# The half split of a small expert's hidden activations, divided between ScalarE and VectorE

## Chip, cores and metric

The kernel runs on one core of a Trainium2 chip. The metric is the device time of one execution in microseconds (us); three executions gave a median of 1910.41 us. The profile comes from one further execution.

## What is computed

The reference runs a stack of eight layers on 256 tokens of 1024 float32 features. Only the last layer matters here, a mixture of eight experts with a gated feed-forward (3584 hidden features), two experts per token:

```python
def moe_swiglu(h, w_router, w_gate, w_up, w_down):
    xf = h.reshape(T, D)                       # T = 256, D = 1024
    logits = (xf @ w_router).astype(jnp.float32)
    top_logits, top_idx = lax.top_k(logits, TOP_K)   # TOP_K = 2 of 8 experts
    gates = jax.nn.softmax(top_logits, axis=-1)
    ...
    def expert_block(args):
        tok, e = args
        xb = xf[tok]
        hb = jax.nn.silu(xb @ w_gate[e]) * (xb @ w_up[e])
        return hb @ w_down[e]
```

## The kernel before

**Splitting.** TensorE multiplies in a reduced float32 format here. To keep full precision every operand is carried as two parts, `high` (a rounded copy) and `low` (the difference to the original), and a product is the sum of high x high, low x high and high x low. The weights come from memory in granules of 1 MB (128 x 2048 floats). SyncE issues their loads into a ring of six `raw` buffers; ScalarE copies a granule to `high` (L1080), VectorE subtracts to get `low` (L1083), both into a ring of three slots (`SPLIT`). So granule n can be split only when TensorE has finished granule n-3, and the load of granule n+6 is issued when the low part of n is written.

**Order.** The experts are sorted by their number of tokens. The three largest ("big", `t` 0 to 2) use up to 128 token slots, the five others (`spot.pairs`, `t` 3 to 7) use 64. A small expert puts the high parts of its 64 tokens in the first 64 stationary columns and the low parts in the other 64, so one pass does what takes two in a big expert: a granule is 8 matmuls of 512 columns instead of 12. The work of an expert is cut into seven steps j of 512 hidden features. The order inside a step is written out in `round_order`: gate j, down j-2, turn j-1, up j. Gate, up and down use two granules each, so a step has six. A turn transposes the hidden activations, so that down can use them as the stationary operand. In `moe_order` the steps of the big experts are laid between those of the small ones by a count of granules; the last expert (`t` 7) has none beside it. Each engine runs through this one list in its own program, and within an engine everything runs in the written order.

**Where a split stands.** On ScalarE and VectorE, `split_upto` puts the splits ahead of the list's items. At item gate j (granules n and n+1) it has already put the split of n+3 there, since that one needs only that TensorE is through with n, the first half of the same item. At an item down both of its granules count that way, so three more splits stand between VectorE's own work at gate j and the down that follows it at once.

**The hidden activations of a small expert.** At turn j TensorE adds the two stacked halves of gate and up and transposes them into one bank (L3921), ScalarE applies silu to the gate half (L4001, tile `turned`), VectorE multiplies by the up half into `whole` (L4151). Then VectorE makes the two parts in `pair_hidden`: it copies `whole` to the high part (L4153) and subtracts for the low part (L4155), with a semaphore wait ahead of each. In the trace `pair_hidden` is named `hT_low`, `turned` and `whole` are `arena`. The same names stand on the matmuls: `hT_low` is the operand of a small expert's down, `hT_high` that of its gate and up, `yT_high` and `yT_low` those of a big expert. The low part's instruction also releases the turn's bank, and TensorE waits for that release ahead of down j. ScalarE takes the results of gate and up out of their banks (L3993).

**Names.** Gate j, turn j and down j are the items of the list; "the first half" is the first granule of an item.

Of the kernel before, what the change touches and what calls it, by code (L numbers as in the profile page):

```python
# [381 lines left out]
HALF = SLOTS // 2  # L382
# [360 lines left out]
class Core:  # L743


    def __init__(self, nc, ctx, w, consts, const_at, out, banks, plan):
# [9 lines left out]
        def sem(name):  # L756
            return ctx.enter_context(nc.semaphore(name))
# [167 lines left out]
        self.stack_ready = sem("stack_ready")  # L925
        self.last_placed = sem("last_placed")
        self.rows_added = [sem("rows_added_whole"), sem("rows_added_pairs")]
        self.hidden_whole = sem("hidden_whole")
        self.hidden_high = sem("hidden_high")
        self.places_cleared = sem("places_cleared")  # L930
        self.places_written = sem("places_written")
        self.places_back = sem("places_back")
# [2540 lines left out]
def hidden_halves(b, i):  # L3473

    pairs = b.pair_hidden[:, i % 2, :].rearrange("p (c n) -> p c n", c=4)
    return pairs[:, :, 0:HALF], pairs[:, :, HALF:]


def four_halves(a):
    return a.rearrange("p (c n) -> p c n", c=4)  # L3480
# [402 lines left out]
def step_tensor(k, pe, b, spot, kind, j, n):  # L3883

    name, more = spot.name(kind, j), spot.more
    if kind in ("gate", "up"):
        for half in range(2):
            pe.wait_ge(k.high_ready, granule_number(k, n + half, spot.r) + 1)
            if kind == "gate" and j == 0:
                k.wait_released(pe, ("moe", "first", half) if spot.t == 0 else spot.name("gather", half), more)  # L3890
            if half == 0:
                k.take(pe, name, more)
            w, out, chunks = expert_parts(k, n + half, 4), k.bank(name), slice(4 * half, 4 * half + 4)
            high = b.pair_tokens[:, chunks, :] if spot.pairs else b.tokens.high[:, chunks, :]
            one_pass(pe, out, high, w.high, half == 0, False)
            if not spot.pairs:
                one_pass(pe, out, b.tokens.low[:, chunks, :], w.high, False, False)
            pe.wait_ge(k.low_ready, granule_number(k, n + half, spot.r) + 1)
            last = one_pass(pe, out, high, w.low, False, half == 1)
            if half == 0:  # L3900
                last.then_inc(k.half_done, 1)
        k.fill(last, name)
        return 2
    if kind == "unplace":
        if spot.r is None:
            pe.wait_ge(k.last_placed, 2 * TILES)
        k.take(pe, name, more)
        for tile in range(TILES):
            last = pe.transpose(k.bank(name)[:, P * tile:P * (tile + 1)], b.placed[:, tile, :], k.ident)
        k.fill(last, name)  # L3910
    if kind == "turn":

        k.wait_released(pe, spot.name("up", j), more)
        k.take(pe, name, more)
        if spot.pairs:
            if spot.turn == 0 and j == 0:
                pe.wait_ge(k.stack_ready, 1)
            for m, rows in enumerate((b.silu[1], b.hidden[1])):
                for c in range(4):
                    at = 4 * HALF * m + HALF * c  # L3920
                    last = pe.matmul(k.bank(name)[:, at:at + HALF], rows[:, j % 2, P * c:P * (c + 1)], b.stack, start=True, stop=True)  # L3921
        else:
            for c in range(4):
                last = pe.transpose(k.bank(name)[:, P * c:P * (c + 1)], b.hidden[0][:, j % 2, P * c:P * (c + 1)], k.ident)
        k.fill(last, name)
    if kind == "gather":
        if j == 0:
            pe.wait_ge(k.gathered[spot.pairs], 16 * (spot.turn + spot.pairs))
        turn_rows(k, pe, b.rows[spot.pairs], name, j, HALF if spot.pairs else P)
    if kind == "join":  # L3930
        k.wait_released(pe, spot.name("expert", j))
        k.take(pe, name)
        k.fill(pe.matmul(k.bank(name)[0:HALF, :], b.stack, b.unjoined[:, 512 * j:512 * (j + 1)], start=True, stop=True), name)
    if kind in DOWN:
        k.wait_released(pe, spot.name("turn", j), more)
        for m, half in enumerate(DOWN[kind]):
            start, stop = j == 0 and half == 0, j == FF_STEPS - 1 and half == 1
            pe.wait_ge(k.high_ready, granule_number(k, n + m, spot.r) + 1)
            w = expert_parts(k, n + m, 2)
            cols = slice(2 * P * half, 2 * P * (half + 1))  # L3940
            if spot.pairs:
                high = b.pair_hidden[:, j % 2, cols].rearrange("p (c n) -> p c n", c=2)
            else:
                hidden = b.hiddenT[:, j % 2, cols].rearrange("p (c n) -> p c n", c=2)
                high = hidden.high
            for q in range(2):
                out, part = spot.name("expert", q), w[:, :, 512 * q:512 * (q + 1)]
                if start:
                    k.take(pe, out, spot.more_late)
                one_pass(pe, k.bank(out), high, part.high, start, False)  # L3950
                if not spot.pairs:
                    one_pass(pe, k.bank(out), hidden.low, part.high, False, False)
            pe.wait_ge(k.low_ready, granule_number(k, n + m, spot.r) + 1)
            for q in range(2):
                out, part = spot.name("expert", q), w[:, :, 512 * q:512 * (q + 1)]
                last = one_pass(pe, k.bank(out), high, part.low, False, stop)
                if stop:
                    k.fill(last, out)
            if not stop:
                last.then_inc(k.half_done, 1)  # L3960
        return len(DOWN[kind])
    return 0
# [8 lines left out]
def moe_scalar(k, act):  # L3971
# [8 lines left out]
    def step(spot, kind, j):  # L3980
# [7 lines left out]
        if kind in ("gate", "up") and spot.pairs:  # L3988
            if j >= 2:
                k.wait_filled(act, spot.name("turn", j - 2))  # L3990
            k.wait_filled(act, name)
            rows = {"gate": b.silu, "up": b.hidden}[kind][1]
            k.release(act.activation(rows[:, j % 2, :], k.bank(name), ACT.Copy), name)  # L3993
        if kind == "turn" and not spot.pairs:
            k.wait_filled(act, name, more)
            act.activation(b.hiddenT.high[:, j % 2, :], k.bank(name), ACT.Copy).then_inc(k.part_ready, 1)
# [54 lines left out]
def moe_vector(k, v):  # L4051
# [71 lines left out]
    def scatter(spot, weight, i):  # L4123
# [3 lines left out]
        part = k.x[:, tile, 512 * half:512 * (half + 1)]  # L4127
        k.release(v.scalar_tensor_tensor(part, k.bank(name), weight, part, ALU.mult, ALU.add), name)

    def step(spot, kind, j):  # L4130
        name, more, more_parts = spot.name(kind, j), spot.more, spot.more_parts
        if kind == "up" and not spot.pairs:
            k.wait_filled(v, name, more)
            k.wait_released(v, spot.name("gate", j), more)
            if j >= 2:
                k.wait_filled(v, spot.name("turn", j - 2), more)
            k.release(v.tensor_tensor(b.hidden[0][:, j % 2, :], k.bank(name), b.silu[0][:, j % 2, :], ALU.mult), name)
        if kind == "up" and spot.t == LAST:
            if j == 0:
                v.wait_ge(k.lists_ready, 1)  # L4140
                count_work()
            elif j <= 4:
                list_work(2 * j - 2, 2 * j)
        if kind == "unplace":
            k.wait_filled(v, name, more)
            k.release(v.tensor_copy(b.unplaced, k.bank(name)[:, 0:TILES * P].rearrange("p (t q) -> p t q", t=TILES)), name)
        if kind == "turn" and spot.pairs:
            k.wait_part(v, name)
            turn = FF_STEPS * spot.turn + j
            whole, (high, low) = b.whole[:, j % 2, :], hidden_halves(b, j)  # L4150
            v.tensor_tensor(whole, k.bank(name)[:, 4 * HALF:], b.turned[:, j % 2, :], ALU.mult).then_inc(k.hidden_whole, 1)  # L4151
            v.wait_ge(k.hidden_whole, turn + 1)
            v.tensor_copy(high, four_halves(whole)).then_inc(k.hidden_high, 1)  # L4153
            v.wait_ge(k.hidden_high, turn + 1)
            k.release(v.tensor_tensor(low, four_halves(whole), high.bitcast(F32), ALU.subtract), name)  # L4155
        if kind == "turn" and not spot.pairs:
            k.wait_part(v, name, more_parts)
            k.release(v.tensor_tensor(b.hiddenT.low[:, j % 2, :], k.bank(name), b.hiddenT.high[:, j % 2, :].bitcast(F32),
                                      ALU.subtract), name)
        if kind == "gather":  # L4160
            rows_vector(k, v, b, name, j, 0, 0, spot.pairs)
# [181 lines left out]
```

## Time and profile before

| | |
|---|---|
| median of three executions | 1910.41 us (1908.32 to 1912.75) |
| the profiled execution | 1907.68 us, its span 1905.7 us |
| TensorE (PE) busy in the span | 1791.5 us, 94% |
| VectorE (DVE) busy | 1516.1 us, 80% |
| ScalarE (ACT) busy | 1233.1 us, 65% |
| weights of the experts, loads | 336 of 1 MB |

The expert layer fills the span from about 1010 us on. The first small expert's turns come some 100 us later. A row of a group has the engine, the line in the kernel, the operation, its tiles as out<-in, and the count; "[0.53 <-DVE low L1083]" says that the engine idled for 0.53 us and what ended that. A busy TensorE is one with a matmul in flight; its ends are modelled and overlap the next start by about 0.16 us.

### The profile page before, as it was taken

What the parts mean: (1) busy time and instruction counts of PE and PEld (TensorE: products, weight loads), DVE (VectorE), ACT (ScalarE), POOL (GpSimd) and SP (SyncE); (2) the same over time, 40 slices, a digit from 0 to 9 for tenths busy, and PEclk for the clock granted to TensorE, in tenths of its full rate; (3) what the DMA queues carried; (4) which work ended last, traced back from release to release, by engine and by line L of the source; (5) the groups of instructions that cost most, each with busy time, mean ns of one, the idle gap of its engine ahead of it and who ended that gap; (6) DMA issues with size and microseconds to landing.
All of it is one profiled execution on the core that took longest, in us unless ns stands there. A gap on an engine that the chain in (4) does not pass through costs nothing.

```text
span 1905.7 us, 23751 instructions
## 1 busy us (share of the span) xinstructions
PE 1791.5 (94%) x8754; PEld 1483.8 (78%) x8754; DVE 1516.1 (80%) x1806; ACT 1233.1 (65%) x1454; POOL 226.0 (12%) x286
## 2 busy tenths in 40 slices
PE   8989998899989899999998999989989999999887
PEld 6867877678878788888887787778877787788665
DVE  7775996858667655454787899989998999899898
ACT  5562135755664453444667688878878888788776
POOL 4113301405011000000007500010000000000000
PEclk9999999999999999999999999999999999999999
DMA  9422335314416245555157999999999999999996
GB/s 355 164 89 82 118 109 184 133 67 177 155 45 221 89 177 180 195 180 196 67 221 281 372 412 420 409 402 410 421 421 377 410 421 412 410 421 421 373 419 279
DMA packets 73624, 509.67 MB, mean 267 GB/s; under 512 B 9296, under 2 KB 9312, under 8 KB 13600
## 3 DMA queue, kind: packets, MB, share of 16 engines
q1 hardware_dynamic: 70736, 498.88, 66.3%
q0 software_dynamic: 2768, 9.21, 1.7%
q8 instruction: 72, 1.18, 0.2%
q14 instruction: 48, 0.39, 0.1%
HBM read 501.77 MB, written 6.32 MB: 267 GB/s over the span
## 4 chain that ended last, share of the span: by engine, by line
PE 47%; DVE 28%; DMA 9%; ACT 8%; issue 4%; POOL 3%; SPq 0%; DVEq 0%; ACTq 0%; POOLq 0%
PE psum L1129 21%; DVE low L1083 18%; DMA raw<-in_moe_weights 8%; PE psum L1523 6%; PE psum L1530 6%; PE psum L1537 6%; ACT high L1080 5%; DVE arena L2262 3%; PE psum L2103 2%; PE psum L3921 1%; PE psum L1563 1%; PE psum L1568 1%; ACT h L1838 1%; POOL places L3628 1%; POOL arena L3633 0%
## 5 line engine op out<-in xcount | busy, mean ns | idle before, releaser
L1083 DVE TENSOR_TENSOR low<-raw,high 128x2048 fp32r<-128x2048 f32 x459 | 1034.5, 2287 | 215.8 <-ACT high L1080 211.1
L1080 ACT ACTIVATE high<-raw 128x2048 fp32r<-128x2048 f32 x459 | 872.1, 1911 | 319.8 <-PE psum L1129 151.2
L1129 PE MATMUL psum<-high,yT_high 128*128 128x512 f32 x776 | 225.8, 398 | 16.2 <-ACT x L4020 5.8
L1129 PE MATMUL psum<-high,yT_low 128*128 128x512 f32 x776 | 221.4, 393 | 0.0
L1129 PE MATMUL psum<-low,yT_high 128*128 128x512 f32 x776 | 214.6, 393 | 0.6 <-DVE low L1083 0.5
L1129 PE MATMUL psum<-high,hT_high 128*128 128x512 f32 x656 | 184.4, 403 | 2.5 <-issue 2.5
L1129 PE MATMUL psum<-low,hT_high 128*128 128x512 f32 x656 | 180.9, 398 | 5.8 <-DVE low L1083 5.2
L1129 PEld LDWEIGHTS psum<-high,yT_high 128*128 128x128 f32 x776 | 143.4, 190 | 46.9 <-ACT high L1080 7.9
L1129 PEld LDWEIGHTS psum<-low,yT_high 128*128 128x128 f32 x776 | 146.3, 189 | 33.3 <-DVE low L1083 2.5
L1129 PEld LDWEIGHTS psum<-high,yT_low 128*128 128x128 f32 x776 | 147.0, 190 | 31.5
L1129 PEld LDWEIGHTS psum<-low,hT_high 128*128 128x128 f32 x656 | 122.2, 190 | 41.9 <-DVE low L1083 16.7
L1129 PEld LDWEIGHTS psum<-high,hT_high 128*128 128x128 f32 x656 | 121.5, 192 | 28.9 <-issue 4.2
L1523 PE MATMUL psum<-high,hT_high 128*128 128x512 f32 (+2 forms) x464 | 124.6, 389 | 0.8 <-issue 0.5
L1530 PE MATMUL psum<-low,hT_high 128*128 128x512 f32 (+2 forms) x464 | 122.2, 385 | 0.0
L1537 PE MATMUL psum<-high,hT_low 128*128 128x512 f32 (+2 forms) x464 | 122.1, 385 | 0.0
L1129 PE MATMUL psum<-high,hT_low 128*128 128x512 f32 x376 | 102.9, 396 | 6.3 <-DVE hT_low L4155 6.3
L1530 PEld LDWEIGHTS psum<-low,hT_high 128*128 128x128 f32 x464 | 86.2, 188 | 17.8 <-DVE low L1100 0.2
L1537 PEld LDWEIGHTS psum<-high,hT_low 128*128 128x128 f32 x464 | 86.3, 188 | 17.2
L1523 PEld LDWEIGHTS psum<-high,hT_high 128*128 128x128 f32 x464 | 85.0, 188 | 18.1 <-issue 1.9
L1129 PEld LDWEIGHTS psum<-high,hT_low 128*128 128x128 f32 x376 | 71.0, 190 | 22.9 <-DVE hT_low L4155 8.0
L1129 PE MATMUL psum<-low,hT_low 128*128 128x512 f32 x280 | 79.8, 407 | 9.3 <-DVE low L1083 8.2
L2103 PE MATMUL psum<-arena,raw 128*128 128x256 f32 x384 | 87.3, 389 | 0.3 <-DVE arena L1429 0.3
(447 smaller groups left out, 2155.6 us busy)
## 6 DMA issues: line engine op xcount, KB each, us to landing
raw<-in_moe_weights SPq DMA_DIRECT2D x336, 1024.0 KB, 9.5
raw<-in_weights SPq DMA_DIRECT2D x132, 1024.0 KB, 4.8
raw<-in_weights SPq DMA_DIRECT2D x2, 896.0 KB, 4.5
raw<-in_weights SPq DMA_DIRECT2D x2, 768.0 KB, 6.3
x<-in_x SPq DMA_DIRECT2D x2, 512.0 KB, 4.1
raw<-in_weights SPq DMA_DIRECT2D x2, 512.0 KB, 3.7
base<-x POOLq DMA_DIRECT2D x1, 1024.0 KB, 6.6
rows<-arena POOLq DMA_DIRECT2D x1, 1024.0 KB, 11.2
```

Source lines behind the costliest of these rows:

```text
L1080: eng.activation(high, raw, ACT.Copy).then_inc(k.high_ready, 1)
L1083: eng.tensor_tensor(low, raw, high.bitcast(F32), ALU.subtract).then_inc(k.low_ready, 1)
L1129: last = pe.matmul(out, lhs[:, c, :], rhs[:, c, :], start=start and c == 0, stop=stop and c == chunks - 1)
L1523: pe.matmul(out, lhs.high[:, at, tile], w.high[:, c, columns], start=(at == 0), stop=False)
L1530: pe.matmul(out, lhs.high[:, at, tile], w.low[:, c, columns], start=False, stop=False)
L1537: last = pe.matmul(out, lhs.low[:, at, tile], w.high[:, c, columns], start=False, stop=(at == kc - 1))
L1563: pe.matmul(out, w.high[:, c, :], k.hT.high[:, c, :], start=(c == 0), stop=False)
L1568: last = pe.matmul(out, w.high[:, c, :], k.hT.low[:, c, :], start=False, stop=(c == KC - 1))
L1838: last = act.activation(probs[:, s % 2, SEQ * m:SEQ * m + e], k.bank(name)[:, SEQ * m:SEQ * m + e], ACT.Exp, bias=low[:, m:m + 1], scale=q ...
L2103: last = pe.matmul(out, w[:, c, P * half:P * (half + 1)], b.hT[:, c, :], start=(c == 0), stop=(c == KC - 1))
L2262: last = v.scalar_tensor_tensor(out, window, weight, out, ALU.mult, ALU.add)
L3628: pool.indirect_dma_start(places, bass.IndirectOffsetOnAxis(ap=place, axis=0), k.entry[:, t, choice, :], None)\
```

## The change

The copy to the high part goes from VectorE at turn j-1 to ScalarE at the end of its step up j. VectorE only multiplies at turn j-1, and releases the bank there; the difference is taken at gate j+1 (at up 6 for j-1 = 5), and gets a semaphore of its own, `hidden_low`, for which TensorE now waits ahead of a small expert's down. The last of the seven steps keeps all three operations together on VectorE.

```diff
@@ step_tensor
     if kind in DOWN:
-        k.wait_released(pe, spot.name("turn", j), more)
+        if spot.pairs:
+            pe.wait_ge(k.hidden_low, FF_STEPS * spot.turn + j + 1)
+        else:
+            k.wait_released(pe, spot.name("turn", j), more)
@@ moe_scalar, step
             rows = {"gate": b.silu, "up": b.hidden}[kind][1]
             k.release(act.activation(rows[:, j % 2, :], k.bank(name), ACT.Copy), name)
+        if kind == "up" and spot.pairs and j >= 1:
+            k.wait_released(act, spot.name("turn", j - 1))
+            act.activation(hidden_halves(b, j - 1)[0], four_halves(b.whole[:, (j - 1) % 2, :]), ACT.Copy).then_inc(k.hidden_high, 1)
@@ moe_vector
+    def low_half(spot, j):
+        high, low = hidden_halves(b, j)
+        v.wait_ge(k.hidden_high, FF_STEPS * spot.turn + j + 1)
+        v.tensor_tensor(low, four_halves(b.whole[:, j % 2, :]), high.bitcast(F32), ALU.subtract).then_inc(k.hidden_low, 1)
+
@@ moe_vector, step
         if kind == "turn" and spot.pairs:
             k.wait_part(v, name)
-            turn = FF_STEPS * spot.turn + j
-            whole, (high, low) = b.whole[:, j % 2, :], hidden_halves(b, j)
-            v.tensor_tensor(whole, k.bank(name)[:, 4 * HALF:], b.turned[:, j % 2, :], ALU.mult).then_inc(k.hidden_whole, 1)
-            v.wait_ge(k.hidden_whole, turn + 1)
-            v.tensor_copy(high, four_halves(whole)).then_inc(k.hidden_high, 1)
-            v.wait_ge(k.hidden_high, turn + 1)
-            k.release(v.tensor_tensor(low, four_halves(whole), high.bitcast(F32), ALU.subtract), name)
+            whole = b.whole[:, j % 2, :]
+            k.release(v.tensor_tensor(whole, k.bank(name)[:, 4 * HALF:], b.turned[:, j % 2, :], ALU.mult), name)
+            if j == FF_STEPS - 1:
+                k.wait_released(v, name)
+                v.tensor_copy(hidden_halves(b, j)[0], four_halves(whole)).then_inc(k.hidden_high, 1)
+                low_half(spot, j)
+        if kind == "gate" and spot.pairs and j >= 2:
+            low_half(spot, j - 2)
+        if kind == "up" and spot.pairs and j == FF_STEPS - 1:
+            low_half(spot, j - 1)
```

VectorE in the last expert, one step of seven, before. The first row is the tail of a run of weight splits; L4118 and L4119 are small bookkeeping operations that stand in this expert's step up.

```order
L1083 TENSOR_TENSOR low<-raw,high 128x2048 [waits high_ready] x4
L4151 TENSOR_TENSOR arena<-psum,arena 128x256 [waits part_ready]
L4153 CAST hT_low<-arena 128x4x64 [waits hidden_whole]
L4155 TENSOR_TENSOR hT_low<-arena,hT_low 128x4x64 [waits hidden_high]
L1083 TENSOR_TENSOR low<-raw,high 128x2048 [waits high_ready]
...
L4121 CAST work<-small 128x10 [waits dve_own]
L1083 TENSOR_TENSOR low<-raw,high 128x2048 [waits high_ready] x5
```

And the same place in the changed kernel, where L4161 is the multiplication and L4139 the difference (of the hidden activations multiplied at the L4161 above it):

```order
L4161 TENSOR_TENSOR arena<-psum,arena 128x256 [waits part_ready]
L1083 TENSOR_TENSOR low<-raw,high 128x2048 [waits high_ready]
...
L4127 CAST work<-small 128x10 [waits dve_own]
L1083 TENSOR_TENSOR low<-raw,high 128x2048 [waits high_ready] x2
L4139 TENSOR_TENSOR hT_low<-arena,hT_low 128x4x64 [waits hidden_high]
L1083 TENSOR_TENSOR low<-raw,high 128x2048 [waits high_ready] x3
L4161 TENSOR_TENSOR arena<-psum,arena 128x256 [waits part_ready]
```

The difference has moved behind three weight splits: the one that stood there before and the two that open the run of five.

TensorE in the last expert at the same step, before: the second half of gate, then down (`hT_low`) and its two granules, each with a wait for its high part and one for its low part.

```order
L1129 MATMUL psum<-low,hT_high 128x512 [waits low_ready]
L1129 MATMUL psum<-low,hT_high 128x512 x3
L1129 MATMUL psum<-high,hT_low 128x512 [waits high_ready,freed_3]
L1129 MATMUL psum<-high,hT_low 128x512 x3
L1129 MATMUL psum<-low,hT_low 128x512 [waits low_ready]
L1129 MATMUL psum<-low,hT_low 128x512 x3
```

After; only the wait ahead of down is another one:

```order
L1129 MATMUL psum<-low,hT_high 128x512 x3
L1129 MATMUL psum<-high,hT_low 128x512 [waits high_ready,hidden_low]
L1129 MATMUL psum<-high,hT_low 128x512 x3
L1129 MATMUL psum<-low,hT_low 128x512 [waits low_ready]
L1129 MATMUL psum<-low,hT_low 128x512 x3
```

Nothing else stands between gate and down on TensorE here, and the wait for the bank (`freed_3`) has become one for the difference.

## Rows read from the trace of the kernel before

**Rows 1.** Stage table: stretch, length; busy us (count) by engine, PEclk, DMA, GB/s

```profile
1166.00:1800.00 634.00, 609.96 (x2841) 492.33 (x2839) 591.46 (x362) 519.80 (x381) 17.27 (x10) 0.98 1.00 409
1800.00:1890.00 90.00, 80.16 (x384) 62.32 (x384) 88.04 (x83) 74.74 (x55) 3.44 (x2) 1.00 0.98 403
```

**Rows 2.** Waits, 1166 to 1890 us: who waited for whom, us, times, longest

```profile
ACT high L1080 <- PE psum L1129: 74.6, 70, 7.7
ACT high L1080 <- DMA raw<-in_moe_weights: 43.6, 80, 1.7
PE psum L1129 <- DVE low L1083: 13.4, 24, 1.2
PE psum L1129 <- DVE hT_low L4155: 9.9, 5, 4.2
PE psum L1129 <- ACT x L4020: 5.8, 2, 2.9
```

**Rows 3.** Groups by line, 1166 to 1890 us: busy us, mean ns, idle before

```profile
L4155 DVE TENSOR_TENSOR hT_low<-arena,hT_low 128x256 fp32r<-128x256 f32 x31 | 13.2, 426 | 1.1
L4153 DVE CAST hT_low<-arena 128x256 fp32r<-128x256 f32 x31 | 9.1, 294 | 1.1
L4001 ACT ACTIVATE arena<-psum 128x256 f32<-128x256 f32 x31 | 11.4, 367 | 0.0
```

**Rows 4.** Order in time, 1473 to 1478 us: start, length, engine; expert 5, gate 2, down 0

```profile
1474.98 1.07 PE L1129 MATMUL psum<-high,hT_high 128*128 128x512 f32 x4
...
1476.05 8.89 DVE L1083 TENSOR_TENSOR low<-raw,high 128x2048 fp32r<-128x2048 f32 x4
1476.79 1.07 PE L1129 MATMUL psum<-high,hT_low 128*128 128x512 f32 x4
```

**Rows 5.** Order in time, 1860 to 1866 us: expert 7, down 3, then turn 4

```profile
1860.47 11.09 DVE L1083 TENSOR_TENSOR low<-raw,high 128x2048 fp32r<-128x2048 f32 x5
1860.75 1.08 PE L1129 MATMUL psum<-high,hT_low 128*128 128x512 f32 x4
...
1862.81 1.20 PE L1129 MATMUL psum<-low,hT_low 128*128 128x512 f32 x4 [0.99 <-DVE low L1083]
...
1866.07 1.89 PE L3921 MATMUL psum<-arena 128*128 128x64 f32 x16
```

**Rows 6.** Order in time, 1788 to 1792 us: a slot released, copied, subtracted

```profile
1788.66 2.29 DVE L1083 TENSOR_TENSOR low<-raw,high 128x2048 fp32r<-128x2048 f32 x1 [0.44 <-ACT high L1080]
1789.23 1.07 PE L1129 MATMUL psum<-high,hT_high 128*128 128x512 f32 x4
1789.43 1.92 ACT L1080 ACTIVATE high<-raw 128x2048 fp32r<-128x2048 f32 x1 [0.80 <-PE psum L1129]
...
1791.38 2.29 DVE L1083 TENSOR_TENSOR low<-raw,high 128x2048 fp32r<-128x2048 f32 x1 [0.43 <-ACT high L1080]
```

**Rows 7.** Order in time, TensorE alone: the first matmuls behind four waits

```profile
1247.83 1.17 PE L1129 MATMUL psum<-high,yT_high 128*128 128x512 f32 x4 [1.62 <-DVE arena L4137]
...
1425.73 2.05 PE L1129 MATMUL psum<-high,yT_high 128*128 128x512 f32 x4 [3.55 <-DVE hT_low L4155]
...
1627.61 1.17 PE L1129 MATMUL psum<-high,yT_high 128*128 128x512 f32 x4 [2.84 <-ACT x L4020]
...
1777.95 2.08 PE L1129 MATMUL psum<-high,hT_low 128*128 128x512 f32 x4 [4.21 <-DVE hT_low L4155]
```

**Rows 8.** Stage table as in rows 1, of stretches behind these waits

```profile
1425.73:1430.79 5.06, 5.06 (x12) 4.00 (x13) 1.11 (x3) 0.00 (x0) 0.92 (x1) 0.50 1.00 418
1627.61:1632.18 4.57, 4.57 (x13) 3.62 (x14) 2.21 (x2) 0.97 (x3) 1.74 (x1) 0.63 1.03 427
...
1777.95:1782.36 4.41, 4.41 (x10) 3.51 (x11) 0.61 (x2) 0.59 (x1) 0.00 (x0) 0.50 1.03 422
```

**Rows 9.** DMA issues of the page: count, KB each, median us from issue to landing

```profile
raw<-in_moe_weights SPq DMA_DIRECT2D x336, 1024.0 KB, 9.5
raw<-in_weights SPq DMA_DIRECT2D x132, 1024.0 KB, 4.8
```

More of the change, by code:

```diff
@@ L927, in __init__ @@
         self.rows_added = [sem("rows_added_whole"), sem("rows_added_pairs")]
-        self.hidden_whole = sem("hidden_whole")
         self.hidden_high = sem("hidden_high")
+        self.hidden_low = sem("hidden_low")
         self.places_cleared = sem("places_cleared")
```

## The prediction, made before the changed kernel ran

> **What bounds the kernel now.** I read the stage table first. From 1166 us, just ahead of the first down that the new order makes wait (below), to 1890 us TensorE is busy for 609.96 + 80.16 = 690.1 of 724 us, VectorE for 679.5, ScalarE for 594.5, and the weights arrive at 409 and 403 GB/s with the DMA engines busy throughout [rows 1]. Three things are close to full at once: TensorE (95%), VectorE (94%) and the loads. The table of waits says how they are tied. ScalarE, which takes each granule first, waits 74.6 us for TensorE to free a slot and 43.6 us for a load [rows 2], so the loads lead in some stretches and TensorE in others. TensorE's own idle time is 724 - 690.1 = 33.9 us. Of it 9.9 us are waits for the hidden activations (five, the longest 4.2), 5.8 us waits for ScalarE at the exchange of two experts, 1.6 us the first wait of [rows 7]; the other 16.6 us are small, and 13.4 of them waits for a low part of the weights [rows 2]. That remainder is what a later TensorE could win back. Everything in this stretch that makes TensorE stand for longer than that lengthens the kernel.
>
> **What is removed.** Of 35 turns 30 lose a copy of 294 ns on VectorE [rows 3], 8.8 us, and some gaps between the three linked operations (1.1 us ahead of the copies, 1.1 ahead of the subtractions [rows 3]). So VectorE gives up about 11 us. It doesn't buy that much: in the stretches that the loads lead, VectorE is not what comes last.
>
> **What is added on ScalarE.** 30 copies of 128x256. The trace has none of them from this memory; the bounds are VectorE's copy of the same tile, 294 ns, and ScalarE's operation of that size out of a bank, 367 ns [rows 3]. I take 367, 11 us in all, beside some 129 us of idle time of ScalarE in this stretch (724 - 594.5, rows 1), of which 74.6 us is waiting for TensorE. Queued behind each copy is the next weight split. It waits for VectorE's multiplication, which stands one split earlier on VectorE than what ScalarE has just made, so the wait is short. I count 0, and at most 11 us if every copy fell on the chain. VectorE's wait for the copy costs nothing either: the copy stands ahead of a weight split on ScalarE that VectorE needs first anyway. SyncE's and GpSimd's programs stay as they are. Releasing the turn's bank after the multiplication instead of 0.7 us later helps nobody, as TensorE waited for that only as its sign that down may begin.
>
> **What is moved, the large term.** The difference goes from turn j-1 to gate j+1, behind two more splits of which the second matters. Call down's granules D and D+1, gate's D-2 and D-1, where nothing lies between the two items. On VectorE the difference stands behind low(D+1), and D+1 takes the slot that D-2 frees. TensorE waits for the difference at the first matmul of D. Before, it needed low(D+1) only at its last four matmuls of down. Counting from T, the moment at which TensorE is through with gate's first half:
> - A slot freed becomes a low part so: TensorE's next item starts at 1789.23, ScalarE at 1789.43 (0.20 later), takes 1.92, VectorE starts at 1791.38, 0.03 later [rows 6]: 2.15 us to the start of the subtraction.
> - Gate's second half takes TensorE 1476.79 - 1474.98 = 1.81 us [rows 4]; its first half takes the same. So the slot for D is free at T - 1.81, and low(D) can start at T + 0.34. A split in a row takes 8.89/4 = 2.22 us [rows 4]. Low(D+1) ends at T + 0.34 + 4.44 = T + 4.78, the difference (0.426 [rows 3]) and its signal (0.05) at T + 5.26.
> - TensorE arrives at T + 1.81. It waits at least 3.45 us, however idle VectorE is otherwise. The ring of three slots forces it.
>
> The same reading of the trace as it ran gives the upper bound. In [rows 4] the second split of the run of four, low(D+1), ends at 1476.05 + 4.45 = 1480.50; the difference would be there at 1480.95, and down began at 1476.79: 4.2 us late. In expert 7 low(D+1) ends at 1860.47 + 4.44 = 1864.91, and down began at 1860.75: 4.6 us late [rows 5].
>
> How many such places? Going through the list, I count the small experts' downs that come straight behind gate (or behind up 6) with no step of a big expert between: three for t = 3, one for t = 4, two for t = 5 (one with transposes between; I count it as half, and no clock term), four for t = 6, six for t = 7, 16 of 30. At the other 14 a big expert's item stands between, then the last split ahead of the difference is one that TensorE needs before down anyway, with four matmuls (0.9 us) still to run behind it against 0.45 us for the difference: 0. The five last steps keep their old form: 0. So the waits are 15.5 x 3.45 = 53.5 us. By the lateness in the trace (3.2 to 4.9 over the sixteen) they would be 63.
>
> **What a wait does to TensorE's clock.** Behind the waits of 3.55 and 4.21 us [rows 7] the granted clock is 0.50, the lower of the two levels (1.2 GHz), for 5.06 and 4.41 us of matmuls; behind 2.84 us it is 0.63 on average over 4.57 us [rows 8]. The work lost is 5.06 x 0.5 = 2.5, 2.2 and 4.57 x 0.37 = 1.7 us, 2.1 on average. Behind 1.62 us four matmuls took 1.17 us instead of 2.05 [rows 7], so no loss. The new waits lie at 3.45 and above, among those that cost: 15 x 2.1 = 31.5 us; bounds 0 and 15 x 2.5 = 38.
>
> **What takes some of it back.** A TensorE that comes later finds its low parts ready: the 16.6 us of small idle time go. Loads and splits get ahead, so that the 3.55 and 4.21 us waits, where the hidden activations stand behind a late split, shrink; I take half of them, 4 us. Together 21 us.
>
> **Sum.** 53.5 + 31.5 - 21 = 64 us on the profiled execution's 1907.68, 1972. The median is 2.7 us higher; I put the two together at 1972.
>
> **Rivals.**
> 1. *The loads cover it.* The loads run at their rate as long as the ring isn't dry, and it has cover: a granule lands 9.5 us after its issue, where a shorter queue in the earlier layers lets one land after 4.8 [rows 9]; 4.7 us of lateness cost a load nothing. Down's start at 1480.95 + 0.05 frees D's slot 1.81 later, and low(D+3) can start 2.15 behind that, at 1484.96; in the trace it started at 1476.05 + 3 x 2.22 = 1482.71 [rows 4]. That is 2.25 us per place for VectorE. If this is made up between places in the mixed part, only the six of expert 7 count, where nothing follows to make it up: 6 x 2.25 = 14, so 1922. Against it: TensorE has 33.9 us of idle time in all, and the places outside expert 7 alone (9.5 x 3.45) take 33 us from it. 10%.
> 2. *Waits without the clock.* If the clock stays up, or slow stretches fall into the waits, 53.5 - 21 = 33, so 1941; if 10 us more is made up, 1932. For it: 1.62 us did no harm. Against: none of the three longer ones went free [rows 8]. 20%.
> 3. *Faster: VectorE's relief wins.* Place: the splits that TensorE waits for, 13.4 us [rows 2]. VectorE's 11 us shorter program brings each forward by up to 0.35 us; with the loads at their rate about half can be won, so 1903. It decides if VectorE finishes low(D+1) before TensorE ends gate, within 1.81 us of T; the slot chain alone is 2.15 us before that subtraction even starts. 7%. The Trainium skill, page "Perfetto Trace Analysis", section "Optimizing Scalar/DVE Operations", speaks for this case: where VectorE is saturated, it says that giving work to ScalarE may make sense. By that rule the sum would be only what is removed, 11 us off, about 1897. This trace agrees that VectorE is near full and ScalarE less so; that the moved step is then waited for by a third engine is what I weigh against it.
> 4. *No difference.* The waits exist but are all made up: within 0.2% of 1910, 3%.
>
> **How the numbers follow.** The forecast has 60%, from 1950 to 2003: 2003 is the median and both upper bounds with little made up, 1910 + 63 + 38 - 8. The range 1932 to 2003 takes in the forecast and rival 2; outside are rivals 1, 3 and 4, 20%. Faster by over 0.2% (about what a measurement here can tell from none): 0.07. Same: 0.03. Slower: 0.90.
>
> **What would show it.** In the trace of after: waits of 3.2 to 4.9 us ahead of 15 or 16 downs of small experts, ended by the difference (L4139), none at the other 14; the granted clock at 0.5 for some us behind most of them; TensorE's idle time in the stretch near 33.9 + 33; steps of expert 7 that grow by some 3 us (3.45 + 2.1 less the waits inside down that fall away); a lower rate of the loads. It is wrong if VectorE reaches the difference before low(D+1), if waits stay under 2 us, or if the loads keep 409 GB/s to the end.

## The result, and the profile after

| | before | after |
|---|---|---|
| median of 4 runs, us | 1909.37 (1906.98 to 1912.75) | 1975.98 (1975.82 to 1976.92) |
| span of the profiled execution, us | 1905.7 | 1975.0 |
| mean granted clock of TensorE | 0.982 | 0.963 |

The ratio is 1.0343, with a 95% interval of 1.0328 to 1.0357: 66.6 us slower, where 62 over the median were forecast. The two profiled executions lie 69.3 us apart (1975.0 - 1905.7); 66.8 of them fall into the region below, the other 2.5 ahead of it.

The stage table of the changed kernel, in stretches like those of [rows 1] (length, then busy us and count of TensorE's matmuls, its weight loads, VectorE, ScalarE, GpSimd, then granted clock, share of the DMA engines, GB/s). The third row is the whole region in which a difference is now late, up to the last down; the same work took 728.60 us before, and that row of the kernel before stands in the fence below it.

```profile
1166.00:1865.00 699.00, 645.61 (x2919) 521.26 (x2919) 608.40 (x362) 540.73 (x417) 21.22 (x12) 0.95 0.97 385
1865.00:1955.00 90.00, 69.95 (x298) 56.11 (x297) 66.54 (x57) 59.66 (x47) 0.00 (x0) 0.86 0.79 309
1168.50:1963.90 795.40, 721.96 (x3246) 582.79 (x3245) 677.26 (x422) 600.62 (x464) 21.22 (x12) 0.94 0.94 372
```

```profile
1166.00:1894.60 728.60, 694.72 (x3247) 558.42 (x3246) 683.44 (x448) 596.73 (x437) 20.71 (x12) 0.99 1.00 406
```

VectorE has 26 instructions fewer and ScalarE 27 more. VectorE is busy 6.2 us less, and the region is 66.8 us longer. Both parts of that can be read off TensorE: its idle time goes from 728.60 - 694.72 = 33.9 us to 795.40 - 721.96 = 73.4 us (+39.5), and the same matmuls take 721.96 us instead of 694.72 (+27.2), at a clock of 0.94 instead of 0.99. The loads, at 409 and 403 GB/s before, run at 385, and at 309 in the last expert: they are no longer short. The page of the profile shows the same. A granule now lands 7.6 us after its issue (9.5 in [rows 9]), and the mean clock drops at the end of the span:

```profile
PEclk9999999999999999999999999999999999898988
...
L1129 PE MATMUL psum<-high,hT_low 128*128 128x512 f32 x376 | 123.6, 458 | 62.7 <-DVE hT_low L4139 62.7
...
raw<-in_moe_weights SPq DMA_DIRECT2D x336, 1024.0 KB, 7.6
```

The table of waits of the changed kernel, 1166 to 1960 us (who waited for whom, us, times, longest), against [rows 2]:

```profile
ACT high L1080 <- PE psum L1129: 171.3, 111, 6.6
DVE low L1083 <- ACT high L1080: 111.9, 102, 5.1
PE psum L1129 <- DVE hT_low L4139: 62.7, 17, 4.7
PE psum L1129 <- ACT x L4026: 5.4, 2, 2.7
ACT high L1080 <- DMA raw<-in_moe_weights: 5.0, 11, 0.6
PE psum L1129 <- DVE low L1083: 1.2, 4, 0.4
```

TensorE waits 62.7 us for the difference, 17 times. The waits that come from the loads have nearly gone: ScalarE waits 5.0 us for loads (43.6 before) and 171.3 us for TensorE (74.6 before), and TensorE's waits for a low part of the weights fell from 13.4 to 1.2 us. The bound has moved from three things that were all nearly full to one chain: slot, high part, low part, difference, down.

That chain in expert 5, down 0, the place of [rows 4] (order in time: start, length, engine, line, operation; what it waited for in brackets):

```profile
1491.20 1.07 PE L1129 MATMUL psum<-high,hT_high 128*128 128x512 f32 x4
1491.43 0.68 DVE L4148 TENSOR_TENSOR arena<-psum,arena 128x512 f32<-128x512 f32 x1
1492.03 4.48 DVE L1083 TENSOR_TENSOR low<-raw,high 128x2048 fp32r<-128x2048 f32 x2
...
1496.43 0.42 DVE L4139 TENSOR_TENSOR hT_low<-arena,hT_low 128x256 fp32r<-128x256 f32 x1
...
1496.90 1.20 PE L1129 MATMUL psum<-high,hT_low 128*128 128x512 f32 x4 [3.73 <-DVE hT_low L4139]
```

T, the moment at which TensorE is through with gate's first half, is 1491.20. The two splits low(D) and low(D+1) follow each other, the difference follows them, and down begins at T + 5.70, where the working had T + 5.26; TensorE stands for 3.73 us. The 0.44 us more come from the start: low(D) stands behind a multiplication of VectorE (L4148, 0.68 us) and starts at T + 0.83, not T + 0.34.

In expert 7 the wait is longer (the steps of [rows 5], a later down):

```profile
1893.22 1.07 PE L1129 MATMUL psum<-high,hT_high 128*128 128x512 f32 x4
1893.48 0.60 ACT L3996 ACTIVATE arena<-psum 128x512 f32<-128x512 f32 x1
1893.55 2.29 DVE L1083 TENSOR_TENSOR low<-raw,high 128x2048 fp32r<-128x2048 f32 x1 [1.01 <-ACT high L1080]
...
1893.97 0.41 ACT L3999 ACTIVATE hT_low<-arena 128x256 fp32r<-128x256 f32 x1
...
1894.28 3.70 ACT L1080 ACTIVATE high<-raw 128x2048 fp32r<-128x2048 f32 x2
...
1895.04 1.07 PE L1129 MATMUL psum<-high,hT_high 128*128 128x512 f32 x4
...
1895.76 0.16 DVE L4124 SCALAR_TENSOR_TENSOR small<-small 128x8 f32<-128x8 f32 x1
...
1896.57 4.49 DVE L1083 TENSOR_TENSOR low<-raw,high 128x2048 fp32r<-128x2048 f32 x2
...
1900.98 0.42 DVE L4139 TENSOR_TENSOR hT_low<-arena,hT_low 128x256 fp32r<-128x256 f32 x1
...
1901.45 2.07 PE L1129 MATMUL psum<-high,hT_low 128*128 128x512 f32 x4 [4.37 <-DVE hT_low L4139]
```

T is 1895.04 here, and low(D) starts at 1896.57, T + 1.53. Two paths lead to it. On VectorE the split before it runs until 1893.55 + 2.29 = 1895.84, T + 0.80, and six small operations for the tokens' bookkeeping (the first is shown) stand behind that. On ScalarE, D's slot is free at 1893.22, but high(D) starts 1.06 us later and not 0.20 as in [rows 6], because the taking out of up's bank (0.60) and the copy of the half (0.41) stand ahead; it is ready some 1.9 us on, at about 1896.2. VectorE's path is the later one.

The clock behind the wait of 4.37 us, and behind one of 2.71 us at the place with the transposes:

```profile
1901.45:1907.60 6.15, 6.15 (x15) 4.79 (x16) 2.54 (x2) 1.91 (x1) 0.00 (x0) 0.50 1.01 413
...
1521.08:1525.30 4.22, 4.22 (x12) 3.31 (x13) 3.94 (x4) 1.67 (x3) 0.00 (x0) 0.60 0.99 408
```

A granted clock of 0.50 is the lower level, 1.2 GHz.

### The profile page after: what moved, and what is told of

Its sections match the earlier page's. It is cut to its first block, busy times and chain, and to the rows that moved or that the text cites. A ratio compares the mean times of both kernels' runs of the same rounds, so it can differ in the third digit from the quotient of the medians.

```text
span 1975.0 us, 23751 instructions
## 1 busy us (share of the span) xinstructions
PE 1820.5 (92%) x8754; PEld 1510.1 (76%) x8754; DVE 1509.0 (76%) x1776; ACT 1238.2 (63%) x1484; POOL 228.3 (12%) x286
## 4 chain that ended last, share of the span: by engine, by line
PE 58%; DVE 23%; ACT 9%; issue 4%; POOL 3%; DMA 3%; DVEq 0%; SPq 0%; ACTq 0%; POOLq 0%
PE psum L1129 32%; DVE low L1083 14%; ACT high L1080 6%; PE psum L1523 5%; PE psum L1537 5%; PE psum L1530 5%; DVE arena L2262 3%; PE psum L3921 2%; DMA raw<-in_moe_weights 2%; PE psum L2103 1%; PE psum L1563 1%; PE psum L1568 1%; ACT h L1838 1%; POOL places L3628 1%; POOL arena L3633 0%
## 5 line engine op out<-in xcount | busy, mean ns | idle before, releaser
L1129 PE MATMUL psum<-high,hT_low 128*128 128x512 f32 x376 | 123.6, 458 | 62.7 <-DVE hT_low L4139 62.7
L1129 PEld LDWEIGHTS psum<-high,hT_low 128*128 128x128 f32 x376 | 82.2, 224 | 87.5 <-DVE hT_low L4139 69.7
L1537 PEld LDWEIGHTS psum<-high,hT_low 128*128 128x128 f32 x464 | 86.3, 188 | 17.2
L1129 PE MATMUL psum<-low,hT_low 128*128 128x512 f32 x280 | 92.3, 459 | 1.5 <-DVE low L1083 1.1
## 6 DMA issues: line engine op xcount, KB each, us to landing
rows<-arena POOLq DMA_DIRECT2D x1, 1024.0 KB, 10.3
```

Source lines behind the costliest of these rows:

```text
L1129: last = pe.matmul(out, lhs[:, c, :], rhs[:, c, :], start=start and c == 0, stop=stop and c == chunks - 1)
L1537: last = pe.matmul(out, lhs.low[:, at, tile], w.high[:, c, columns], start=False, stop=(at == kc - 1))
```

## The experiments

Six kernels ran, the first four together beside one set of runs of the kernel before (median 1911.65), the last two beside another (1910.91). "The sixteen" are the places that the forecast counted, where gate (or up 6) comes straight ahead of down: (expert, step) = (3: 2, 3, 5), (4: 4), (5: 0, 1), (6: 0, 1, 2, 5), (7: 0 to 5). All diffs are against the changed kernel.

### The position alone: e1_early and e2_late_only

e1 keeps the copy on ScalarE and issues the difference ahead of gate's weight splits. Step 5 keeps the old form.

```diff
-        if kind == "up" and spot.pairs and j >= 1:
+        if kind == "up" and spot.pairs and 1 <= j <= FF_STEPS - 2:
...
-        if kind == "gate" and spot.pairs and j >= 2:
-            low_half(spot, j - 2)
...
     for index, (t, kind, j) in enumerate(MOE_ORDER):
+        if kind == "gate" and t >= BIG and j >= 2:
+            low_half(Spot(t), j - 2)
         done = split_upto(k, v, done, MOE_GRANULES, index)
```

> The copy stays on ScalarE for steps 0 to 4, but the difference stands ahead of the weight splits of item gate instead of behind them; step 5 is handled like step 6 (all three operations on VectorE at its turn). Theory (the difference stands behind a split that needs a slot freed by gate's first half): the waits of TensorE for the difference ahead of the places in question fall from 62.7 us to under 10, the clock stays at 1.00 behind them, and the time comes back to that of the kernel before, 1905 to 1912. Rival (the copy on ScalarE, 27 to 30 times 409 ns and its wait, is what delays the splits): the copy is still there, so more than half of the loss stays, over 1940.

e2 does the reverse: VectorE makes the copy again, in the turn, and the difference stays late.

```diff
-        if kind == "up" and spot.pairs and j >= 1:
-            k.wait_released(act, spot.name("turn", j - 1))
-            act.activation(hidden_halves(b, j - 1)[0], ...).then_inc(k.hidden_high, 1)
...
+            k.wait_released(v, name)
+            v.tensor_copy(hidden_halves(b, j)[0], four_halves(whole)).then_inc(k.hidden_high, 1)
             if j == FF_STEPS - 1:
-                k.wait_released(v, name)
-                v.tensor_copy(hidden_halves(b, j)[0], four_halves(whole)).then_inc(k.hidden_high, 1)
                 low_half(spot, j)
```

> The copy goes back to VectorE at the turn, where it stood before; only the difference stays late, where the change puts it. Theory: as slow as the changed kernel, 1965 to 1980, with the same 16 waits, a little shorter in expert 7, where ScalarE's copy (409 ns) stands in the chain of a split. Rival (ScalarE's copy): near the kernel before, under 1930.

Measured: e1 1913.87 us, ratio 1.0011 [1.0001, 1.0021]; e2 1974.53 us, ratio 1.0322 [1.0302, 1.0342]. The waits of e1 from 1166 us on:

```profile
ACT high L1080 <- DMA raw<-in_moe_weights: 39.7, 71, 1.8
...
PE psum L1129 <- DVE hT_low L4139: 10.3, 6, 3.8
```

and of e2, where the difference is L4136:

```profile
PE psum L1129 <- DVE hT_low L4136: 61.7, 17, 4.7
...
ACT high L1080 <- DMA raw<-in_moe_weights: 17.0, 34, 0.7
```

At the place of expert 7 shown above, e2 has these rows (gate's second half begins at 1893.22, which is T):

```profile
1891.40 1.07 PE L1129 MATMUL psum<-high,hT_high 128*128 128x512 f32 x4
...
1892.16 3.71 ACT L1080 ACTIVATE high<-raw 128x2048 fp32r<-128x2048 f32 x2
...
1894.64 0.08 DVE L4122 DVE_READ_ACCUMULATOR2_ANT small<- 128x1 f32 x1
1894.76 4.50 DVE L1083 TENSOR_TENSOR low<-raw,high 128x2048 fp32r<-128x2048 f32 x2
...
1899.64 2.07 PE L1129 MATMUL psum<-high,hT_low 128*128 128x512 f32 x4 [4.37 <-DVE hT_low L4136]
```

Without the copy ahead of it high(D) starts 0.76 us behind the freed slot and not 1.06, yet low(D) starts at T + 1.54, right behind the bookkeeping, and the wait is the same 4.37 us. For expert 7 I had expected waits a little shorter than the changed kernel's. Five of the six are not (they differ by 0.02 us at most). The sixth, down 4, has no bookkeeping ahead of it: low(D) waits for high(D) there in the changed kernel and starts at T + 1.19, in e2 at about T + 0.8, and the wait falls from 4.01 to 3.73 us. This is where the copy on ScalarE shows, with 0.28 us.

With the copy moved and the difference early, TensorE waits 10.3 us for hidden activations, as before the change (9.9), and at most 0.2% is lost. With the difference late and the copy where it was, 61.7 of the 62.7 us of waits and 62.9 of the 66.6 us are there, with intervals that overlap. The position costs the time; the copy costs nothing that these runs can tell from none. e1 also shows that the copy's move gains nothing: it came out 2 us over the kernel before, with an interval that just excludes no change, and above my 1912.

### Which places: e3_fourteen and e6_last_only

e3 has the change at the 14 other places alone; the sixteen (the set WAITED) and step 6 keep the old form.

```diff
-        if kind == "up" and spot.pairs and j >= 1:
+        if kind == "up" and spot.pairs and j >= 1 and (spot.t, j - 1) not in WAITED:
...
-            if j == FF_STEPS - 1:
+            if j == FF_STEPS - 1 or (spot.t, j) in WAITED:
...
-        if kind == "gate" and spot.pairs and j >= 2:
+        if kind == "gate" and spot.pairs and j >= 2 and (spot.t, j - 2) not in WAITED:
...
-        if kind == "up" and spot.pairs and j == FF_STEPS - 1:
+        if kind == "up" and spot.pairs and j == FF_STEPS - 1 and (spot.t, j - 1) not in WAITED:
```

> The change only at the 14 places where a big expert's item stands between gate and down; the 16 others keep the three operations together on VectorE. Theory: no wait over 1 us at any of the 14, the time within 0.2% of the kernel before, 1906 to 1913. Rival (each moved copy and difference costs something wherever it stands): 14/30 of the loss, about 1940.

e6 has it in expert 7 alone: six of the sixteen, with nothing of another expert behind them.

```diff
-        if kind == "up" and spot.pairs and j >= 1:
+        if kind == "up" and spot.t == LAST and j >= 1:
...
-            if j == FF_STEPS - 1:
+            if j == FF_STEPS - 1 or spot.t != LAST:
...
-        if kind == "gate" and spot.pairs and j >= 2:
+        if kind == "gate" and spot.t == LAST and j >= 2:
...
-        if kind == "up" and spot.pairs and j == FF_STEPS - 1:
+        if kind == "up" and spot.t == LAST and j == FF_STEPS - 1:
```

> The change only in the last expert, which has no big expert beside it: 6 of the 16 places. In the two traces the lag of the changed kernel grows there from 43.7 to 69.3 us, 25.6 us for the six. Theory (each place costs by itself, what is made up is local): 1932 to 1940. Rival (the lag is one account over the whole layer, and a kernel that comes in on time has slack of its own, in the loads' cover of 4.7 us and the small waits of 15 us, to pay the first places with): under 1928.

Measured: e3 1910.72 us, ratio 0.9990 [0.9978, 1.0002]; e6 1934.03 us, ratio 1.0123 [1.0097, 1.0149]. In e3 (the difference is L4140) TensorE waits for it 6.3 us in 4 times, none over 1 us at the 14 places, and the loads lead as before:

```profile
ACT high L1081 <- DMA raw<-in_moe_weights: 49.2, 84, 1.8
...
PE psum L1130 <- DVE hT_low L4140: 6.3, 4, 3.8
```

In e6 the last expert looks as it does in the changed kernel (stage table, then the first and the last of its six waits):

```profile
1809.00:1920.00 111.00, 86.25 (x368) 68.97 (x367) 83.10 (x76) 70.67 (x57) 0.81 (x1) 0.86 0.77 303
```

```profile
1819.85 2.07 PE L1129 MATMUL psum<-high,hT_low 128*128 128x512 f32 x4 [4.70 <-DVE hT_low L4139]
...
1911.86 2.07 PE L1129 MATMUL psum<-high,hT_low 128*128 128x512 f32 x4 [2.84 <-DVE hT_low L4139]
```

The 14 places are free, and e3 came out where it was expected. VectorE's relief is tested there too, with 12 of the copies on ScalarE in that stretch and 20 left on VectorE, and by e1 with 25 copies moved; neither gave anything that can be measured. The six places of expert 7 cost 23 of the 66 us, 3.9 us each. Their waits come to 24.7 us, and e6's matmuls in the whole region take 10.9 us longer (705.60 against 694.72), so a part was made up even though the last expert has nothing beside it: TensorE's other idle time fell by some 8 us.

### The clock: e4_filled

This kernel adds work. Ahead of the wait, at the 13 of the sixteen with a step over 0, TensorE multiplies by a tile of zeros 22 times and adds the products to a bank; that takes 2.73 us. GpSimd fills the tile once (left out here).

```diff
     if kind in DOWN:
+        if (spot.t, j) in WAITED and j >= 1:
+            for i in range(22):
+                pe.matmul(k.bank(spot.name("expert", i % 2))[:, 0:2 * P], b.pair_tokens[:, i % KC, :], k.zero[:, :], start=False, stop=False)
         if spot.pairs:
             pe.wait_ge(k.hidden_low, FF_STEPS * spot.turn + j + 1)
```

> The changed kernel with 22 matmuls of 256 columns by a tile of zeros ahead of the wait at 13 of the 16 places (those with step 0 left out), about 2.5 us of TensorE work that adds zeros to the expert's bank. They lie inside waits of 2.7 to 4.7 us. It tells the wait from the clock. If the slow clock costs what the sum said (1.5 to 2.5 us a place on 13 places, 20 to 33 us), the clock stays at 1.00 there and the time falls to 1943 to 1958. If the clock costs nothing of its own, because the low parts of the weights set the pace behind the wait, the time stays at 1970 to 1980.

Measured: 1955.03 us, ratio 1.0231 [1.0208, 1.0253]. A place in expert 7, TensorE alone (the difference is L4145, the zeros L3940), and the stage row of the 12 us around it:

```profile
1878.21 2.73 PE L3940 MATMUL psum<-zero,hT_high 128*128 128x256 f32 x22
...
1882.74 1.20 PE L1131 MATMUL psum<-high,hT_low 128*128 128x512 f32 x4 [1.80 <-DVE hT_low L4145]
1883.78 1.08 PE L1131 MATMUL psum<-low,hT_low 128*128 128x512 f32 x4
```

```profile
1878.00:1890.00 12.00, 10.20 (x64) 8.99 (x63) 10.05 (x6) 7.57 (x6) 0.00 (x0) 1.00 0.96 365
```

The waits for the difference fell from 62.7 to 29.5 us, and 13 x 2.73 = 35.5 us of zeros took their place: 65.0 in sum, so the lateness is what it was, or 2 us more. Yet the kernel is 21 us faster than the changed one, as expected if the slow clock has a cost of its own. Here the clock stays at 1.00 behind a wait of 1.80 us, where it was 0.50 behind one of 4.37. It stays up so at 12 of the 13 places; behind the wait of 1.88 us at 1900.29 it is 0.70 over 5.71 us. Those 21 us are the clock's part at these places, by experiment. Most of the other 45 are the lateness itself; the three places left without zeros (waits of 3.73, 3.79 and 4.70 us) still have the low clock behind them.

### The dose: e5_between

The difference stands behind one of the two late splits instead of behind both.

```diff
     for index, (t, kind, j) in enumerate(MOE_ORDER):
+        late = t >= BIG and (kind == "gate" and j >= 2 or kind == "up" and j == FF_STEPS - 1)
+        if late:
+            until = done
+            while until < len(MOE_GRANULES) and MOE_GRANULES[until - SPLIT][5] < index:
+                until += 1
+            while done < until - 1:
+                split_expert_part(k, v, done)
+                done += 1
+            low_half(Spot(t), j - 2 if kind == "gate" else j - 1)
         done = split_upto(k, v, done, MOE_GRANULES, index)
```

> The changed kernel with the difference one weight split earlier: behind that of down's first granule D, ahead of that of D+1. Theory (the wait is the slot chain): T + 0.34 + 2.22 + 0.43 + 0.05 = T + 3.04 against TensorE's arrival at T + 1.81, so each of the 16 waits falls by 2.22 us to about 1.2, sum 15 to 30 us instead of 62.7, the clock stays up behind them, and nearly all of it is made up: 1911 to 1925. Rival (a late difference costs about the same wherever behind a split it stands, or waits of 1.2 us bring the clock down too): over 1935.

Measured: 1925.09 us, ratio 1.0070 [1.0049, 1.0091], 0.09 us over the range that I expected. It is slower than the kernel before by an interval that excludes no change. The waits of e5 from 1166 us on, and one place in expert 7:

```profile
PE psum L1129 <- DVE hT_low L4139: 30.7, 17, 3.8
...
DVE hT_low L4139 <- ACT hT_low L3999: 6.5, 5, 1.7
```

```profile
1856.79 2.29 DVE L1083 TENSOR_TENSOR low<-raw,high 128x2048 fp32r<-128x2048 f32 x1
...
1859.00 0.42 DVE L4139 TENSOR_TENSOR hT_low<-arena,hT_low 128x256 fp32r<-128x256 f32 x1
...
1859.47 1.19 PE L1129 MATMUL psum<-high,hT_low 128*128 128x512 f32 x4 [2.17 <-DVE hT_low L4139]
```

In experts 3 to 6 the waits at the sixteen are mostly 1.5 to 1.6 us (between 0.5 and 1.9), in expert 7 1.5 to 2.5; their sum is 26.9 us against 59.4. That they would fall to 1.2 us was too low, and that the clock would stay up behind them missed at four of the sixteen (waits of 1.93, 2.32, 2.17 and 1.81 us).

The first half of the delay costs 14 us and the second another 51. In the region of the profile (741.6 us in e5) TensorE's idle time apart from the sixteen is 17.8 us, where it was 33.9: 16 of the 26.9 us of waits were made up, and the matmuls take 2.2 us longer. From e5 to the changed kernel the waits grow by 32.5 us, only 3.8 more are made up, and the matmuls take another 25.1 us. In e5 the difference also waits for the copy on ScalarE, 6.5 us in five times, a wait that neither the changed kernel nor e1 shows.

None of these kernels is measurably faster than the kernel before.

## Why the prediction was right, and where it missed

**The place of the loss, right.** Sixteen places were counted ahead, expert by expert, and told from 14 others by what stands between gate and down. The trace has a wait of 2.7 us or more at each of the sixteen, ended by L4139, 59.4 us in all; the 14 others have none. Four of the sixteen lie under the 3.2 us that the forecast gave as the least. A seventeenth (3.2 us) is the 4.21 of [rows 7], which was there before.

**The size of a wait, taken too low.** The forecast was 15.5 x 3.45 = 53.5 us. In experts 3 to 6 the waits are 4.09, 3.78, 2.84, 3.86, 3.73, 2.71, 3.79, 3.79, 3.25 and 2.85; in expert 7 they are 4.68, 4.37, 4.37, 4.44, 4.01 and 2.86. What missed:
- "It waits at least 3.45 us, however idle VectorE is otherwise": the least possible wait was taken as the value, with low(D) at T + 0.34 on an idle VectorE. VectorE isn't idle there. At the place of expert 5 shown above the step's multiplication (0.68 us) moves low(D) to T + 0.83 and the wait to 3.73; most places of experts 3 to 6 lie between that and 4.1. In expert 7 the split before low(D) ends at T + 0.80 and the bookkeeping at T + 1.50, so low(D) starts at T + 1.53 and down at T + 6.41, with a wait of 4.37. The other reading, the lateness in the trace as it ran (63 us over the sixteen), had these operations in it and is as near to 59.4 as the 53.5, from the other side.
- "A slot freed becomes a low part so: ... 2.15 us": this row came from a place where nothing stood ahead on ScalarE. In expert 7 it is 0.86 us more. Where the bookkeeping stands, it costs nothing only because VectorE is later still, as e2 shows; at down 4 the copy's part in it costs 0.28 us. So "I count 0" for ScalarE's queue holds within 1 us over all places, but not by the reason given.
- The places behind an up (step 5 of experts 3, 6 and 7) stand 2.84 to 2.86 us: there a turn, 1.9 us of TensorE ([rows 5]), lies between the two items whose slots D and D+1 take. D's slot is free that much earlier, low(D) is out of the way, and low(D+1), from the slot freed at T, starts at T + 2.15 and sets the wait alone. The count took these places like the others, at 3.45.
- The place with transposes was counted as half a wait without clock loss. It is a wait of 2.71 us, with a clock of 0.60 behind it.

**The clock, right in size.** 31.5 us were taken. The same matmuls take 27.2 us longer, stretches with the lower clock go from 4 to 20 (the four that were there before, and one behind each of the sixteen), and e4 gives back 21 us by keeping TensorE at work at 13 places. The four matmuls right behind a wait, by which the working judged the wait of 1.62 us, are a poor sign: behind the 3.73 us of expert 5 they took 1.20 us, and yet the clock over the 5.00 us from there is 0.66. For that wait of 1.62 us the trace has no lower clock later either. Rival 2, the waits without the clock, is out.

**What is made up, nearly right, for partly another reason.** I took 21 us: 16.6 of small waits and half of the two long ones. TensorE's idle time apart from the sixteen fell from 33.9 to 73.4 - 59.4 = 14.0 us, so 19.9. The two long waits became 2.58 and 3.24 us, 1.9 us less together instead of 4. So the growth of the region, 66.8 us, divides into 59.4 + 27.2 - 19.9; the 19.9 is what is left over for the other two, so this is a division and no check. The working had 53.5 + 31.5 - 21 = 64. The term of the waits was 5.9 too low and the clock's 4.3 too high, and that the total came so close is partly luck.

**What is removed and added.** The copy takes 411 ns on ScalarE; 367, the row out of a bank, was too low and was offered as the upper bound:

```profile
L3999 ACT ACTIVATE hT_low<-arena 128x256 fp32r<-128x256 f32 x27 | 11.1, 411 | 0.4 <-DVE arena L4161 0.3
...
L4139 DVE TENSOR_TENSOR hT_low<-arena,hT_low 128x256 fp32r<-128x256 f32 x33 | 13.8, 419 | 0.2
```

The difference took 419 ns (426 before), and neither number moves the time by what e1, e2 and e3 can show. The Trainium skill, page "ScalarE: Activation LUTs", section "What ACT_TABLE_LOAD costs", gives 186 ns plus 0.833 ns per element for an ACTIVATE with immediate scale and bias, an estimate of 399 ns for 256; the trace agrees within 12 ns, and this was the better source for the price.

**The rivals.** Rival 1, the loads cover it, falls with e6: the six places cost 23 us alone (it had 14), and the other ten, where it saw everything made up, cost the rest. It was right that the first waits are made up in part, 16 of 26.9 us in e5. Rival 3, VectorE's relief wins, falls with e3 and e1. The Trainium skill, page "Perfetto Trace Analysis", section "Optimizing Scalar/DVE Operations", says that where VectorE is saturated, giving work to ScalarE may make sense. Here VectorE was busy for 94%, and the move brought nothing: e1, with 25 copies moved and the difference kept early, measured 1.0011 [1.0001, 1.0021], and e3, with 14 copies and differences moved where no one waits for them, 0.999 [0.9978, 1.0002]. The whole change measured 1.034. What decides in this kernel is whose end is waited for.

**What stays open.** Whether a fourth slot for the low parts would take the waits away wasn't tried. Why e1 is 2 us over the kernel before isn't settled: its waits are those of before, and so small a difference may lie in the runs.

## What to carry to other kernels

Before an operation is put later on its engine, write down the chain by which the operations now ahead of it can start at all; where they need a ring's slot that the consumer itself frees, the consumer waits for the whole round however idle the engines are. TensorE's slack pays for most of the first waits (16 of 26.9 us here), and then each costs its own length and the clock behind it, so a test with half the delay tells little of the whole (14 us against 66). A step that is late at some places and free at others is best costed at each place by its own queue, the small operations on both engines included.

## What was unexpected of the hardware

The clock doesn't follow the length of one wait. In e5 it stayed at 1.00 behind a wait of 2.50 us and fell to 0.50 behind one of 2.32 and to 0.63 behind one of 1.81 (the stage rows of the matmuls behind the waits of 2.32, 1.81 and 2.50, in this order):

```profile
1841.51:1846.00 4.49, 4.49 (x11) 3.52 (x12) 4.42 (x2) 2.76 (x3) 0.00 (x0) 0.50 1.01 420
1891.33:1896.00 4.67, 4.67 (x13) 3.69 (x14) 4.35 (x2) 2.54 (x2) 0.00 (x0) 0.63 1.03 433
1825.13:1829.50 4.37, 4.37 (x22) 3.69 (x23) 4.37 (x3) 2.31 (x2) 0.00 (x0) 1.00 1.01 416
```

Ahead of the 2.32 TensorE had stood for 0.73 us just before, with 1.20 us of matmuls between; ahead of the 2.50 it had not. Ahead of the 1.81 there was no such pause either, so this isn't the whole rule, and what the rule is stays open here. For a forecast, the rows at either level carried further than a limit on the wait: 15 places at 2.1 us were taken and 27.2 us measured.
